# MLP weights of the second and third weight set: cast into the on-chip rings by the first group that uses them, then stored to HBM as bf16

## The edit

The CAST steps of the MLP weights of sets 1 and 2 are gone, and CAST_RATE is lowered. by_cast(q) is true for the first four passes of all and for the 8 passes of group 5 and the 8 of group 7. In those passes POOL loads the f32 weights into the ring buffers with a casting DMA, once PE is done with the buffer and its last contents are stored, and SP stores the bf16 contents to the HBM copy. Groups 6 and 8 load that copy, as before. In the new passes the store's step comes one ring step earlier than in the first four.

```diff
--- before.py
+++ after.py
@@ -1,3 +1,4 @@
+import itertools
 import numpy as np
 from contextlib import ExitStack
 import concourse.bass as bass
@@ -38,12 +39,22 @@
 SCALE_AT = 'P4'
 BLEND_AT = 'CB'
 GROUPS = (3, 3, 5, 6, 5, 6, 5, 6, 6)
-CAST_RATE = (0, 1, 2, 2, 2, 1, 3, 3, 0)
+CAST_RATE = (0, 1, 1, 1, 1, 1, 0, 0, 0)
 PRE = 4
 CASTS = ([(w, 0, p) for p in range(PRE, NPASS) for w in ('up', 'dn')] + [('in', 1, i) for i in range(6)] + [('o', 1, i) for i in range(2)]
-         + [(w, 1, p) for p in range(NPASS) for w in ('up', 'dn')]
-         + [('in', 2, i) for i in (3, 4, 1, 0, 2, 5)] + [('o', 2, i) for i in range(2)]
-         + [(w, 2, p) for p in range(NPASS) for w in ('up', 'dn')])
+         + [('in', 2, i) for i in (3, 4, 1, 0, 2, 5)] + [('o', 2, i) for i in range(2)])
+FIRST = tuple(list(itertools.accumulate(GROUPS, initial=0)).index(n) for n in (0, NA + 1, NA + 1 + NM))
+
+
+def layer_of(q):
+
+    return sum(q // NPASS >= f for f in FIRST) - 1
+
+
+def by_cast(q):
+
+    return q < PRE or q // NPASS in FIRST[1:]
+
 
 
 class Sig:
@@ -1240,7 +1251,7 @@
                 elif kd_ == 'UP':
                     m, ntok, c, f0 = s['m'], s['ntok'], 2 * s['q'] + s['fc'] // 2, s['fc'] % 2 * 128
                     wu = wu_ring[c % 3]
-                    en.wait_ge((wu_ld if s['q'] < PRE else wu_hw)[c % 3], c)
+                    en.wait_ge((wu_ld if by_cast(s['q']) else wu_hw)[c % 3], c)
                     for slot, tt in zip(s['ch'], s['ts']):
                         if tt['direct']:
                             for hm in tt['hm']:
@@ -1254,7 +1265,7 @@
                 elif kd_ == 'DN':
                     m, np_, half, wd = s['m'], rows(t), s['half'], wd_ring[s['q'] % 2]
                     en.wait_ge(usq_done, s['un'])
-                    en.wait_ge((wd_ld if s['q'] < PRE else wd_hw)[s['q'] % 2], s['q'])
+                    en.wait_ge((wd_ld if by_cast(s['q']) else wd_hw)[s['q'] % 2], s['q'])
                     en.wait_ge(mb_done[m % 3], m - 3)
                     for fc in range(4):
                         ins = e.matmul(MB[m % 3][0:np_, :], lhsT=uT[s['ui']][:, fc, s['off']:s['off'] + np_], rhs=wd[:, fc, half * 512:(half + 1) * 512], start=(fc == 0), stop=(fc == 3))
@@ -1879,14 +1890,16 @@
                         e.dma_start(out=mns[:], in_=c_mns).then_inc(cm_ld.h, cm_ld.up('all', 16))
                 elif kd_ == 'WU':
                     c = s['c']
-                    if s['q'] < PRE:
+                    if by_cast(s['q']):
                         en.wait_ge(mb_full, s['prior'])
-                        en.wait_ge(wu_st[c % 3], c - 3)
+                        if by_cast((c - 3) // 2):
+                            en.wait_ge(wu_st[c % 3], c - 3)
                         load_wu(s['l'], s['p'], c)
                 elif kd_ == 'WD':
-                    if 2 <= s['q'] < PRE:
+                    if s['q'] >= 2 and by_cast(s['q']):
                         en.wait_ge(mb_full, s['prior'])
-                        en.wait_ge(wd_st[s['q'] % 2], s['q'] - 2)
+                        if by_cast(s['q'] - 2):
+                            en.wait_ge(wd_st[s['q'] % 2], s['q'] - 2)
                         load_wd(s['l'], s['p'], s['q'])
                 elif kd_ == 'CAST':
                     n, (what, l, i) = s['n'], s['what']
@@ -2164,16 +2177,18 @@
                 elif kd_ == 'WU':
                     q, l, p_, c = s['q'], s['l'], s['p'], s['c']
                     r = c % 3
-                    if c < 2 * PRE + 3:
-                        en.wait_ge(wu_ld[r], c - 3)
-                        e.dma_start(out=w_ub[0][c - 3], in_=wu_ring[r][:]).then_inc(wu_st[r].h, wu_st[r].up(c - 3, 16))
-                    if q >= PRE:
+                    for cs_ in ([c - 3] if c < 2 * PRE + 3 else []) + ([c - 2] if c >= 2 * PRE + 2 else []):
+                        if by_cast(cs_ // 2):
+                            en.wait_ge(wu_ld[cs_ % 3], cs_)
+                            e.dma_start(out=w_ub[layer_of(cs_ // 2)][cs_ % (2 * NPASS)], in_=wu_ring[cs_ % 3][:]).then_inc(wu_st[cs_ % 3].h, wu_st[cs_ % 3].up(cs_, 16))
+                    if not by_cast(q):
                         en.wait_ge(mb_full, s['prior'])
-                        if c < 2 * PRE + 3:
+                        if by_cast((c - 3) // 2):
                             en.wait_ge(wu_st[r], c - 3)
                         cl_ = c % (2 * NPASS)
-                        if l == 0 and p_ < PRE:
-                            en.wait_ge(wu_st[cl_ % 3], cl_)
+                        cf = FIRST[l] * 2 * NPASS + cl_
+                        if by_cast(cf // 2):
+                            en.wait_ge(wu_st[cf % 3], cf)
                         else:
                             n = CASTS.index(('up', l, p_))
                             en.wait_ge(w_cast[n % 4], n)
@@ -2181,15 +2196,17 @@
                 elif kd_ == 'WD':
                     q, l, p_ = s['q'], s['l'], s['p']
                     if q >= 2:
-                        if q < PRE + 2:
-                            en.wait_ge(wd_ld[q % 2], q - 2)
-                            e.dma_start(out=w_db[0][q - 2], in_=wd_ring[q % 2][:]).then_inc(wd_st[q % 2].h, wd_st[q % 2].up(q - 2, 16))
-                        if q >= PRE:
+                        for qs in ([q - 2] if q < PRE + 2 else []) + ([q - 1] if q >= PRE + 1 else []):
+                            if by_cast(qs):
+                                en.wait_ge(wd_ld[qs % 2], qs)
+                                e.dma_start(out=w_db[layer_of(qs)][qs % NPASS], in_=wd_ring[qs % 2][:]).then_inc(wd_st[qs % 2].h, wd_st[qs % 2].up(qs, 16))
+                        if not by_cast(q):
                             en.wait_ge(mb_full, s['prior'])
-                            if q < PRE + 2:
+                            if by_cast(q - 2):
                                 en.wait_ge(wd_st[q % 2], q - 2)
-                            if l == 0 and p_ < PRE:
-                                en.wait_ge(wd_st[p_ % 2], p_)
+                            qf = FIRST[l] * NPASS + p_
+                            if by_cast(qf):
+                                en.wait_ge(wd_st[qf % 2], qf)
                             else:
                                 n = CASTS.index(('dn', l, p_))
                                 en.wait_ge(w_cast[n % 4], n)
```

## The program it belongs to

```python
for l in range(DEPTH):                      # DEPTH = 2
    h = rms_norm(x, attn_norm[l])
    mix, nk, nv, ns = mixer(h, ...)         # projection by w_in, window attention, HGRN2 recurrence
    x = x + jnp.einsum('ble,ed->bld', mix, w_o[l])
    h = rms_norm(x, mlp_norm[l])
    u = jnp.square(jax.nn.relu(jnp.einsum('bld,df->blf', h, w_up[l])))     # 1024 -> 4096
    x = x + jnp.einsum('blf,fd->bld', u, w_down[l])                        # 4096 -> 1024
return rms_norm(x, final_norm), ...
```

## The kernel as it stood

| what | value |
|---|---|
| time, median of 3 runs | 2667.55 us |
| the profiled execution: time | 2668.84 us |
| its span, of the slowest core (6) | 2667.8 us |
| spans of the 8 cores | 2646.4 to 2667.8 us |
| PE busy / DVE / ACT / POOL | 91% / 60% / 48% / 26% |
| DMA moved by that core, over the span | 404.74 MB |
| queue of the hardware DMAs (q1) | 325.00 MB, 37.8% of 16 engines' span |
| queue of POOL's casting DMAs (q0) | 76.32 MB, 21.6% |
| casts from HBM to HBM, w_up: 512 KB each as bf16 | x40, 11.6 us to landing (median), issued 59.4 to 1447.8 us |
| the same, w_down: 1024 KB each | x20, 18.9 us, issued 63.5 to 1448.3 us |
| ring loads by SP, w_up: 512 KB each | x136, 5.0 us, issued 233.3 to 2623.3 us |
| the same, w_down: 1024 KB each | x68, 6.6 us, issued 245.4 to 2621.0 us |

### Profiler output for the unedited kernel

The page is one execution under the profiler, slowest core; times in us unless marked ns, Lnnn a source line. Parts: engine busy times, 40 slices in busy tenths (PEclk is TensorE's granted clock), DMA queues, the critical chain, the costliest instruction groups (busy, mean ns, idle before and its releaser), DMA issues.

```text
span 2667.8 us, 53588 instructions; the slowest of 8 cores (2646.4 to 2667.8 us)
## 1 busy us (share of the span) xinstructions
PE 2431.3 (91%) x16251; PEld 1418.3 (53%) x16251; DVE 1588.7 (60%) x3367; ACT 1284.3 (48%) x3140; POOL 700.7 (26%) x1189
## 2 busy tenths in 40 slices
PE   4789999999999799995999999998899889999898
PEld 1356666655665454552555555554555445555454
DVE  1346766665666575673676655555566656677556
ACT  2555565555565333552555435445455655543212
POOL 3323222232232102331333213322343443310000
PEclk9899999999999999997999999999999999999999
DMA  9977368696778886689577852245224522246522
GB/s 163 132 130 181 136 184 193 159 185 159 147 136 177 192 253 165 142 201 168 151 148 170 251 179 96 75 147 191 76 92 150 202 96 80 70 134 180 184 95 99
DMA packets 170275, 404.74 MB, mean 152 GB/s; under 512 B 66752, under 2 KB 102768, under 8 KB 155760
## 3 DMA queue, kind: packets, MB, share of 16 engines
q1 hardware_dynamic: 150576, 325.00, 37.8%
q0 software_dynamic: 19424, 76.32, 21.6%
HBM read 400.39 MB, written 138.94 MB: 202 GB/s over the span
## 4 chain that ended last, share of the span: by engine, by line
PE 72%; DMA 13%; DVE 5%; issue 4%; ACT 4%; POOL 2%; SPq 1%; DVEq 0%; ACTq 0%; POOLq 0%
PE MB L1260 19%; PE MB L1252 19%; PE FB L1013 16%; PE BB L1159 6%; DMA xp<-X 3%; DMA X<-x_a 2%; PE FB L1034 2%; DMA w_in_sb<-w_in 2%; DMA w_ub<-w_up 2%; PE MB L1043 1%; DMA x<-xacc 1%; PE FB L1058 1%; PE BB L1018 1%; DMA ft<-st_in 1%; PE BB L1124 1%
## 5 line engine op out<-in xcount | busy, mean ns | idle before, releaser
L1260 PE MATMUL MB<-wd,uT 128*128 128x512 bf16 (+1 forms) x2880 | 729.2, 382 | 6.1 <-DVE xacc L1799 3.8
L1252 PE MATMUL MB<-hTm,wu 128*128 128x384 bf16 (+4 forms) x4608 | 705.7, 298 | 26.9 <-DMA hTm<-hp 12.8
L1799 DVE SCALAR_TENSOR_TENSOR xacc<-MB,r2t,xacc 128x512 f32<-128x512 f32 (+1 forms) x720 | 533.5, 747 | 151.2 <-PE MB L1260 140.4
L1013 PE MATMUL FB<-w_in_sb,hT 128*128 128x512 bf16 (+1 forms) x2504 | 564.8, 371 | 33.8 <-DMA w_in_sb<-w_in 24.3
L1252 PEld LDWEIGHTS MB<-hTm,wu 128*128 128x128 bf16 x4608 | 420.2, 99 | 242.0 <-issue 47.3
L1791 DVE TENSOR_TENSOR uT<-uT 128x384 bf16<-128x384 bf16 (+4 forms) x576 | 230.7, 402 | 444.0 <-ACT uT L1518 439.9
L1518 ACT ACTIVATE uT<-MB 128x384 bf16<-128x384 f32 (+4 forms) x576 | 245.1, 427 | 470.8 <-PE MB L1252 466.9
L1260 PEld LDWEIGHTS MB<-wd,uT 128*128 128x128 bf16 (+1 forms) x2880 | 268.6, 99 | 268.0 <-issue 34.3
L1013 PEld LDWEIGHTS FB<-w_in_sb,hT 128*128 128x128 bf16 x2504 | 245.1, 100 | 286.5 <-issue 63.0
L1159 PE MATMUL BB<-w_o_sb,tq 128*128 128x512 bf16 x720 | 172.8, 388 | 2.7 <-ACT tq L1442 2.7
L1826 POOL TENSOR_TENSOR ft<-ft,cosp 128x64 f32<-128x64 f32 x43 | 13.7, 318 | 482.9 <-ACT ft L1285 455.1
(11 more groups left out here) (217 smaller groups left out, 3269.4 us busy)
## 6 DMA issues: line engine op xcount, KB each, us to landing
wu<-w_ub SPq DMA_DIRECT2D x136, 512.0 KB, 5.0
wd<-w_db SPq DMA_DIRECT2D x68, 1024.0 KB, 6.6
X<-x SPq DMA_DIRECT2D x53, 512.0 KB, 5.2
w_ub<-w_up POOLq DMA_DIRECT2D x40, 512.0 KB, 11.6
w_db<-w_dn POOLq DMA_DIRECT2D x20, 1024.0 KB, 18.9
xp<-X SPq DMA_DIRECT2D x39, 512.0 KB, 3.3
xacc<-xp SPq DMA_DIRECT2D x37, 512.0 KB, 5.6
x<-xacc SPq DMA_DIRECT2D x32, 512.0 KB, 5.8
```

What stands on the lines that cost most here:

```text
L1013: ins = e.matmul(FB[fb % 2][:, 0:c1 - c0], lhsT=hT[:, kc, :], rhs=w_in_sb[gi][:, kc, :], start=(kc == 0), stop=(kc == 7))
L1252: ins = e.matmul(MB[m % 3][:, 0:ntok], lhsT=wu[:, kc, f0:f0 + 128], rhs=hTm[:, kc, s['c0']:s['c0'] + ntok], start=(kc == 0), stop=(kc == 7))
L1260: ins = e.matmul(MB[m % 3][0:np_, :], lhsT=uT[s['ui']][:, fc, s['off']:s['off'] + np_], rhs=wd[:, fc, half * 512:(half + 1) * 512], start= ...
L1799: e.scalar_tensor_tensor(out=xh, in0=MB[m % 3][0:np_, :], scalar=r2t[0:np_, t['g']:t['g'] + 1], in1=xh, op0=ALU.mult, op1=ALU.add).then_in ...
```

## Expected

The prediction took PE, 91% busy, to set the time, so only its holes could be won. It summed 2667.5 - 28 - 4 + 7 to about 2642 us, range 2612 to 2688.

## On the chip

The kernel needs nearly the same time, 0.48% more.

The kernel became slightly slower: 2674.74 us (median of 10 runs) against 2660.72 us of the kernel before (10 runs); the ratio is 1.0048, 95% interval 1.0034 to 1.0063. Both kernels also have executions in which one die ran at a lower clock; the ratios here are without them. The two profiled executions stand at 2674.18 and 2668.84 us. The one before lies above nine of its kernel's ten runs, so the two traces account for about 5 us of the 14 between the medians; where the other 9 us are is not shown.

A forecast was written before the change was run, and what follows sets the result against it.

The forecast's parts named there:

- the hole at 1200 to 1260 us: Where casts of sets 1 and 2 ran: PE loses 31.2 us idle, about 4 to lower clock; 28 of 35 us won.
- the smaller DMA waits near 600 and 860 us: Shorter waits earlier in the stretch the casts leave (600 to 1450 us): may give 4 us more.
- gave back 7 us: Loss allowed at the seams where groups 5 and 7 begin, and for POOL waiting for PE before it issues.
- half of the engines' time: Groups 5 and 7: a set's casts take about half the DMA engines' time in eight 35 us passes; this fits.
- The price of a cast: From the casting queue's 43.4% of 125 us for 6.29 MB: a 16.8 MB set takes 145 us of all engines.
- PE should not wait often for a ring load: Groups 5 and 7: a w_down cast lands in 18.9 us, its buffer free a pass before it is needed.
- The slower case ahead of the result: Late ring casts, 3 us in each of 16 passes, 15 us per seam, hole stays: about 2745 us; chance 0.11 (over 2% slower).

## Looking back

### Why the prediction was wrong

The forecast was 2642 us, 19 us or 0.7% less than the 2660.72 us of the kernel before, in a range of 2612 to 2688. The time went the other way, to 2674.74 us, within the range.

Two places carry the account. The seam is where the MLP begins group 5 and SP reloads w_in for the next weight set of the mixer. The sample tile is the second one, which the mixer takes during group 7; its 16 recurrence states of 256 KB go through a ring of three buffers. Stretches are medians over the eight cores.

- Main cause: the casts were moved off a place where the DMA engines were full and onto two places where single transfers stand on the path that sets the end. By the traces the move gained 56.4 us up to the last load of the tiles with set 1 and lost 60.8 us behind it. With no casts of the MLP weights of sets 1 and 2 at all the kernel took 2618.59 us (ratio 0.9817), and none of the gain was lost.
- The prediction said that the hole at 1200 to 1260 us would shrink and give 28 of its 35 us. That was right in kind: PE was busy for 98.16 us of 1200 to 1300 us after, against 68.20 before (the slowest core of each), and the stretch between the first and the last load of the tiles with set 1 got 33.4 us shorter.
- It gave 4 us to the smaller DMA waits near 600 and 860 us. That was too small. The first of those loads came 23.0 us sooner. The chain of the kernel before has waits of 23.86, 15.05 and 19.42 us for transfers there.
- It gave back 7 us, for the seams of groups 5 and 7 and for POOL's waits for PE. This is the step that failed. The loss was 21.7 us at the seam of group 5, 31.1 us in the stretch of the sample tile, and 8.0 us in the other two stretches. The seam was named and priced far too low; the sample tile was not in the sum at all.
- At the seam the DMA engines were full for 55 us (core 5). SP issued a weight store directly behind the reload of w_in; the store took 35.57 us, and POOL could fill its buffer only then. PE waited 14.0 to 15.9 us for that one load on all eight cores, and nowhere for w_in's groups, though these landed in 28.4 us and not in 13.6. With the new stores and the waits for them taken out and the casting loads kept, the seam took 348.0 us against 366.9, as short as without casts. No run kept the stores and dropped the waits for them alone, so what the store's bytes would cost without the wait stays open.
- It argued that half of the engines' time, added to a DMA share of 0.27 or 0.29, fits. Both windows lie in quiet stretches: the sample tile had a share of 0.62 before the change (2340 to 2480 us, core 5), and 0.79 after. The price of a cast was too high rather than too low, 8.6 us of all 16 engines for each MB; in 2100 to 2500 us, most of group 7, the casts into the rings took about 5.8. The conclusion was wrong even so, since single state loads are what PE waits for. Their longest landing rose from 6.4 to 14.0 us (core 5), PE's wait behind them to 21.4 us, and the clock fell to 0.91. From the first to the last of the 16 loads it took 108.9 us after, 82.6 before, 98.0 with the stores taken out, and 82.5 without casts.
- It said that PE should not wait often for a ring load. That was right outside the seam: on core 5 PE waited for one once in the whole span. Nor did POOL's waits for PE cost much: with the same waits and order, but bf16 loads and small stores, the ratio to the kernel before was 0.9823, against 0.9817 without casts.
- The slower case ahead of the result, 3 us in each of 16 passes and 15 us at each of two seams, had the right kind of cause and missed the place: one seam lost 21.7 us, the stretch in which group 7 begins 2.6 us, and the sample tile 26.3 us.

Three more runs bear the cause out. With only set 1 cast in the ring and set 2 from HBM to HBM, the stretch of the sample tile went back to 344.4 us (346.4 before), and the seam of group 5 rose to 392.3 us, since both kinds of cast ran there; the kernel took 2670.66 us. With only set 2 in the ring the seam went back to 347.8 us (345.2 before), the sample tile's stretch stayed at 375.9 us, and the kernel took 2670.78 us. Both are as fast as the kernel before, within 0.4%. With the casts made free of every wait, from HBM to HBM but still in groups 5 and 7, the kernel was 2.0% slower than before. No placement that was tried beat the kernel before: each keeps casts beside something that is short of DMA.

### What to carry to other kernels

A transfer that is moved costs what its new neighbours lose, so look for the single DMAs that the chain of waits hangs on (the reload at a seam, a ring of small states) and keep bulk traffic away from them; the mean share of the DMA engines doesn't show them, and a share read in a quiet stretch doesn't hold for a busy one (0.29 against 0.62 here). Price each part of a move by itself: here the new waits between the engines cost at most 2.3 us in a stretch where the transfers behind them were small, and the bytes, with the waits for the stores that carry them, about 55 us in all (median spans of 2662.4 and 2607.3 us). A store that frees a ring buffer landed in 8.2 us in the median of the span, and in 35.57 us directly behind a large reload on the same queue.

### What the runs showed of the hardware that was not expected

- The engines' time that a cast of f32 to bf16 takes varied more among casts from HBM to HBM than between those and casts into the rings. From HBM to HBM it was 8.6 us of all 16 engines per MB of bf16 with the engines full (before, 1150 to 1275 us: 43.4% of 125 us for 6.29 MB), 7.1 us in 1280 to 1400 us (37.4% of 120 us for 6.29 MB), and 5.2 us in a quiet stretch (w_in's casts after, 600 to 740 us: 13.7% of 140 us for 3.67 MB). From HBM into the rings it was 5.6 us (after, 1600 to 1800 us: 17.0% of 200 us for 6.05 MB) and 5.8 us (2100 to 2500 us, core 5, after and before, less the cache loads that stand alone before: 20.7% of 400 us for 14.16 MB).

```profile
q0 software_dynamic: 9176, 15.21, 24.1%
```

```profile
q0 software_dynamic: 6288, 1.05, 3.4%
```

- Over the span the casting queue moved 76.32 MB in both kernels, for 21.6% of the engines' time before and 18.3% after.
- A load of 256 KB beside casts and stores kept nearly its median (4.3 to 5.4 us on core 5) while its longest landing doubled (6.4 to 14.0 us). The wait grew by the tail.
- The casts of MLP weights landed sooner in the rings (8.2 us for 512 KB, 10.5 us for 1024 KB, medians of the page after) than between places in HBM before (11.6 and 18.9 us). That the target makes the difference is not shown: w_in's casts of 1024 KB, from HBM to HBM in both kernels, also went from 12.9 to 9.9 us when there were fewer casts beside them.
